# Expert stages of a two-layer decoder step: transposing and evicting the next expert's rows before the pending down product

## The edit

TensorE's order in the expert loop becomes gate_up(k), turn_rows(k+1), down(k-1), and VectorE's becomes hidden(k), evac_rows(k+1), y_half(k-1). The same is done for the two experts ahead of the loop. All instructions, buffers, waits and counts stay as they are. The order of SyncE's, ScalarE's and GpSimd's work is not touched.

```diff
@@ moe_t (TensorE)
                 gate_up(0, 1, base + 2)
+                turn_rows(0, 2)
                 down(0, 0, base + 4)
-                turn_rows(0, 2)
                 gate_up(0, 2, base + 5)
+                turn_rows(0, 3)
                 down(0, 1, base + 7)
-                turn_rows(0, 3)
                 with pe.Fori(0, 6) as i:
                     for k in range(2):
                         b = base + 8 + 3 * k
                         gate_up(i, 3 + k, b)
+                        turn_rows(i, 4 + k)
                         down(i, 2 + k, b + 2)
-                        turn_rows(i, 4 + k)
@@ moe_v (VectorE)
                 for k in (1, 2):
                     hidden(0, k)
+                    evac_rows(0, k + 1)
                     y_half(0, k - 1)
-                    evac_rows(0, k + 1)
                 with e.Fori(0, 6) as i:
                     for k in range(2):
                         hidden(i, 3 + k)
+                        evac_rows(i, 4 + k)
                         y_half(i, 2 + k)
-                        evac_rows(i, 4 + k)
```

## The program it belongs to

```python
hid = jax.nn.silu(jnp.einsum('td,edf->tef', hf, w_gate)) * jnp.einsum('td,edf->tef', hf, w_up)
y = jnp.einsum('tef,efd->td', hid * gate[..., None].astype(hid.dtype), w_down)
```

## Baseline

| | |
|---|---|
| median of 3 runs | 1577.45 us (1575.89 to 1577.81) |
| span of the profiled execution | 1573.3 us |
| the profiled execution's time outside the span | not recorded; median less span is 4.15 us |
| TensorE matmul busy | 1257.1 us, 80% of the span |
| VectorE busy | 605.7 us, 38% |
| ScalarE busy | 438.7 us, 28% |
| DMA | 270.88 MB, mean 172 GB/s |
| mean granted TensorE clock | 0.901 of full speed |

### Profiler output for the unedited kernel

The page is one execution under the profiler, slowest core; times in us unless marked ns, Lnnn a source line. Parts: engine busy times, 40 slices in busy tenths (PEclk is TensorE's granted clock), DMA queues, the critical chain, the costliest instruction groups (busy, mean ns, idle before and its releaser), DMA issues. The chain is left out here.

```text
span 1573.3 us, 22571 instructions
## 1 busy us (share of the span) xinstructions
PE 1257.1 (80%) x8931; PEld 1097.9 (70%) x8931; DVE 605.7 (38%) x1165; ACT 438.7 (28%) x1018; POOL 161.9 (10%) x129
## 2 busy tenths in 40 slices
PE   2799999987999837888842998947997963888890
PEld 1799999986999737777732998835335963777770
DVE  2322133349322331111116369879665332111115
ACT  4323244442212400000006443327444240000001
POOL 0300000004000020000011035551000002000002
PEclk9899999999999758999985999968998955999995
DMA  8562322221222126888881256561452204788855
GB/s 242 213 256 87 100 81 81 83 91 56 82 81 81 54 109 224 321 319 323 320 269 68 81 173 217 203 247 54 161 183 85 81 0 179 297 322 321 323 218 200
DMA packets 113408, 270.88 MB, mean 172 GB/s; under 512 B 11094, under 2 KB 69742, under 8 KB 105134
## 3 DMA queue, kind: packets, MB, share of 16 engines
q1 hardware_dynamic: 92768, 230.77, 41.3%
q0 software_dynamic: 9424, 33.13, 5.6%
q10 hardware_dynamic: 11142, 5.96, 1.4%
HBM read 225.43 MB, written 44.40 MB: 172 GB/s over the span
## 5 line engine op out<-in xcount | busy, mean ns | idle before, releaser
L999 PE MATMUL ps<-hT_parts,wh 128*128 128x260 f32 x1280 | 367.6, 287 | 0.0
L1145 PE MATMUL ps<-U,ring 128*128 128x128 f32 x2048 | 240.9, 279 | 44.4 <-DVE U L1604 44.4
L1145 PEld LDWEIGHTS ps<-U,ring 128*128 128x128 f32 x2048 | 235.1, 195 | 52.1 <-issue 33.5
L999 PEld LDWEIGHTS ps<-hT_parts,wh 128*128 128x128 f32 x1280 | 247.1, 193 | 0.0
L997 PE MATMUL ps<-x_parts,wh 128*128 128x260 f32 x768 | 220.1, 287 | 8.7 <-ACTq L764 7.9
L998 PE MATMUL ps<-x_parts,ring_parts 128*128 128x260 f32 x768 | 217.8, 284 | 0.0
L1366 DVE TENSOR_TENSOR ring_parts<-ring,wh 128x1024 fp32r<-128x1024 f32 x80 | 97.9, 1224 | 249.4 <-ACT wh L725 249.4
L997 PE MATMUL ps<-V_parts,wh 128*128 128x260 f32 x512 | 148.4, 290 | 7.3 <-DVE U_parts L1482 4.3
L997 PEld LDWEIGHTS ps<-x_parts,wh 128*128 128x128 f32 x768 | 145.9, 190 | 9.1 <-ACTq L764 8.0
L998 PE MATMUL ps<-V_parts,ring_parts 128*128 128x260 f32 x512 | 147.0, 287 | 0.0
L998 PEld LDWEIGHTS ps<-x_parts,ring_parts 128*128 128x128 f32 x768 | 145.7, 190 | 0.0
(11 more groups left out here) (249 smaller groups left out, 1761.1 us busy)
## 6 DMA issues: line engine op xcount, KB each, us to landing
ring<-in_w_e_gate SPq DMA_DIRECT2D x32, 1024.0 KB, 4.9
ring<-in_w_e_up SPq DMA_DIRECT2D x32, 1024.0 KB, 7.7
ring<-in_w_e_down SPq DMA_DIRECT2D x32, 1024.0 KB, 8.6
ring<-in_w_uv SPq DMA_DIRECT2D x24, 1024.0 KB, 5.5
U<-slots_dram SPq DMA_DIRECT2D x32, 512.0 KB, 5.6
slots_dram<-U SPq DMA_DIRECT2D x32, 512.0 KB, 9.0
ring<-in_cache_k SPq DMA_DIRECT2D x32, 512.0 KB, 4.4
ring<-in_cache_v SPq DMA_DIRECT2D x32, 512.0 KB, 5.1
```

The costliest lines, as they stand in the source:

```text
L999: ins = pe.matmul(to, wh[:, chunk % 2, c, :], rhs_l(c, half), start=False, stop=last and c == DC - 1)
L1145: ins = pe.matmul(ps[:, 2 + q, f * SLOTS:(f + 1) * SLOTS], w[:, c, (f % 2) * P:(f % 2 + 1) * P], xsT[:, q, c, :], start=c == 0, stop=c == ...
```

## Measured

The kernel now needs 2.9% less time.

The changed kernel takes 1531.13 us (median of 4 runs, 1526.11 to 1534.13), the kernel before 1577.63 us in the runs beside it. The ratio is 0.9714, 95% interval 0.9688 to 0.974. The forecast was 1532, range 1529 to 1543, which as a ratio to 1577.45 is 0.9712.

The account below looks back on a forecast made before the run. TensorE, waiting on VectorE's one eviction, was taken to set an expert's pace. 28 cycles saving 1.64 us each, 45.9 less 0.5, take span 1573.3 to 1527.9; with 4.15 from span to median, 1532 us, range 1529 to 1543.

Parts of the forecast that it names:

- The cycle without it: TensorE per expert: transposes 0.89, down 3.43, gate and up 7.13 us, in all 11.45 against 13.09, saving 1.64.
- The upper bound of 11.71: TensorE's cycle if run-out and start-up stay: 1.04 + 3.43 + 7.24 = 11.71 us, saving 1.38 per expert.
- The cover: Time by which VectorE's eviction ends before the down product that hides it: 1.9 us.
- G: The moment a gate and up product ends on TensorE, from which the prediction counts times within an expert's cycle.
- Switches: Rival: TensorE's three new changes between product kinds cost time, giving 1539 or 1548 us; range 1535 to 1548, chance 0.07.
- The waits that move: Transposes wait earlier in TensorE's queue for the rows, slack 4.8 us; up weights have slack 6.7 us.
- two of the rivals: DMA just short, 11.7 us a cycle, 1535.5 us, chance 0.07; DMA the bound, 12.5 us a cycle, 1557, chance 0.06.
- the need: DMA time for one expert's 4.19 MB: between 10.2 and 12.5 us, taken as 11.3 or less.
- two cases: DMA just short, 1535 to 1538 us, chance 0.07; DMA the bound, 1538 to 1557 us, chance 0.06.
- The tail of layer 0: DMA work after layer 0's last gate and up product, up to the gathers: predicted to start about 0.5 us late.
- the lull: Stretch before layer 0's tail with DMA share 0.28 over 1.5 us, giving 1.1 us of free time.
- The sum: Both layers: 2 x 14 x 1.64 = 45.9 us, less 0.5: 45.4 off span 1573.3; median 4.15 above span.

Follow-up runs that it names:

- a: The kernel before with only TensorE's new order, VectorE's order as before: ratio 1.0128 to the kernel before.
- b: The kernel before with only VectorE's new order, TensorE's order as before: ratio 1.0021 to the kernel before.
- e: The changed kernel with 0.5 MB of useless loading more per expert: ratio 0.9733 to the kernel before, the changed kernel having 0.9714.
- f: The changed kernel with 0.5 MB less loaded per expert, the down product using half a load twice: ratio 0.9714 to the kernel before.
- k: The changed kernel with 1 MB of useless loading more per expert: ratio 0.9848 to the kernel before, 21.1 us slower than the changed kernel.
- c: The kernel before with the whole change in layer 1 only, layer 0 in the old order: ratio 0.9859 to the kernel before.
- d: The kernel before with 0.5 MB of useless loading more per expert, for 13 experts of each layer: ratio 1.0001 to the kernel before.
- i: The changed kernel with expert 1's transposes and eviction also moved ahead of expert 0's gate and up product: ratio 0.9675 to the kernel before.
- l: The changed kernel with each eviction's multiply done twice, 2.44 us instead of 1.22: ratio 0.9747 to the kernel before.

## Afterwards

### Why the prediction was right

- **What bounds an expert.** VectorE's eviction alone stood between TensorE and the next product. Right; shown by the timeline after and by a and b.
- **The cycle without it, 0.89 + 3.43 + 7.13 = 11.45 us.** Measured 0.87 + 3.44 + 7.14 = 11.45. The step that mattered was to take more than the printed idle of 1.32 us: the run-out of the transposes and the start of the next product go with it, so 1.64 us per expert and not 1.4 (the printed idle of the 28 waits that went is (44.4 - 5.9)/28 = 1.37 on average; 1.32 is one of the short ones). The upper bound of 11.71 was not needed.
- **The cover.** The eviction was placed at G + 1.05 to G + 2.4 and the end of the down product at G + 4.3; measured G + 1.07, G + 2.29 and G + 4.31 (G = 646.09). From its end to the load of the next product's first weights (649.97) it is 1.6 us. Doubling the eviction cost nothing in 14 of 16 experts.
- **Switches.** No gap at any of the three new ones, the loop's end among them.
- **The waits that move.** The rows' slack was given as 4.8 us. They are issued at G + 0.86 as said, but land after 7.8 us instead of 5.7, because the stream before them has not ended: slack 2.8 us, and steady (7.9 us to landing at 704 to 716 us, 7.8 at 749 to 761). Nothing waited. The 4.8 was mis-sized, and it was the cover that two of the rivals were worked out from.
- **DMA.** That it would not bind was right. The size was not: the need was taken as 11.3 us at the mean rate of a stream with pauses in it, which made it look like 0.15 us from the bound, and a chance of 0.13 was given to two cases that e and f exclude. The limit of 358 GB/s in the Trainium skill's page DMA: Bandwidth & Descriptors (Specifications) is passed by e at 411 and k at 420 GB/s with one core at work; here the measurement decides.
- **The tail of layer 0.** 0.5 us were subtracted, 1.03 measured. In before, a, b, c and d, whose layer 0 has the old order on one engine at least, it is 18.57 to 19.49; in the changed kernel, e, f, i and l it is 19.87 to 20.17. So about 1 us is real, though a single pair of traces doesn't show it: before and c, with the same layer 0, are 0.62 apart. The mechanism, DMA work that is left over at the end, is the one that I gave, and its size was wrong. In the 18 us from the start of the last two down products DMA moves 5.39 to 5.40 MB in before, c and d, and 6.18 to 6.32 MB in the changed kernel, e, f, i and l. Its share in the first 1.5 of them is 0.21 to 0.23 in the former and 0.96 to 1.08 in the latter, so the lull is filled. In a and b, with one half of the change, it is 5.59 and 6.09 MB at tails of 19.26 and 19.46 us. My sum took the last cycle as 1.64 us shorter and left out that the down product of expert 13 also comes 0.89 us later, behind the last transposes. The store of expert 13 waits for it, and the next stage's loads stand behind that store. They are issued 8.39 us ahead of the last two down products before and 5.77 after, 2.6 us later (first before, then after):

```profile
791.83 9.84 SPq L506 DMA_DIRECT2D ring<-in_w_q  x4
```

```profile
766.31 8.53 SPq L506 DMA_DIRECT2D ring<-in_w_q  x4
```

With both terms the estimate is 1.64 + 0.89 less some 1.2 us of lull (1.5 us at a share of 0.21), 1.3 us; measured 1.03. No run changed this alone.
- **The sum.** 45.9 from the cycles, measured 45.9 in the profiled executions. The median came to 1531.13 for 1532. I took the 4.15 us between span and median for time around the span; the runs list 1526.11 us for the span of 1524.3, so 1.8 of it is that and the rest was scatter between runs. That the median came within 1 us is luck: the four runs spread over 8 us, and beside the later runs, with the kernel before at 1573, the same ratio is 1528. What was forecast well is the difference, 45.4 us for 46.5 between the medians and 45.0 by the ratio at 1573.

### What to carry to other kernels

When an engine waits for a short eviction with independent work queued right behind, count the whole cycle over many repeats with and without it: run-out and start-up on both sides go too, here 0.27 us on top of the 1.37 printed on average. Both ends of the hand-over must move, since an engine that runs in order keeps the eviction behind whatever it does first: moving only the transposes cost 20 us. Ask of a nearly full DMA share how many GB/s it carries, and test it by adding bytes, before it is called the bound.

### What was not expected of the hardware

- A DMA share of 0.99 left room for another 0.5 MB per expert: 358 GB/s at 0.99 and 411 GB/s at 1.02, with the same cycle of TensorE. Only with 1 MB more, at 420 GB/s, did TensorE begin to wait. (The profile prints shares a little above 1.)
- Code that was not touched moved by 4.7 us between two executions, 3.1 of them around a change of stage, where the clock was granted at 0.61 or 0.73 over 20 us. In all profiled executions of this case but f's the code ahead of layer 0's expert 0 is the same, and its transposes start anywhere between 587.88 us (i) and 593.95 (before). The 4.7 us are as much as a tenth of the gain, so the difference of two spans has to be taken apart by stage before it is put down to a change.
- SyncE's issue of a load (`in_w_k` at the end of layer 0, at 775.71 in the changed kernel) took 2.22 us instead of 0.54. It took 0.54 in before, a, c and d, where DMA's share in the first 1.5 us of the last two down products was 0.21 to 0.54, and 1.26 to 2.22 in the changed kernel, b, e, f, i and l, where it was 0.96 to 1.08. So it goes with DMA work still pending; what in it makes the issue long was not tried. The store behind it was issued 5.94 us after the last two down products began, instead of 4.40.
